# Gates and first products moved into the attentions' steps in a two-block transformer kernel

## The diff under test

Latent layer: the Silu of each gate is taken as soon as its product is out, in the memory attention's steps, ahead of its trip to DRAM. The last gate's product is run between the first head's latent products, on a slab moved in the weight stream, and its gate never leaves the chip. The accumulator slots of maxima and latent products change places. Inside the heads' steps VectorE multiplies each finished tile with its gate straight from `ot`, ScalarE makes the high part and VectorE the low part; tile 5, the last pair's, is left for the end and comes last in the output projection's order. The attention's output of this layer no longer goes through DRAM, but for the two memory tiles. Second layer: the forget product follows the memory queries, both queries are scaled before either is split, and each of 17 memory steps may hold a part of the first pair's q, k, v products on TensorE and an operation of the forget chain on ScalarE or VectorE. Memory scores use slot 0, the forget products slot 1.

```diff
+    MEM_STEPS, MEM_SLOT, FOX_SLOT = 16, 0, 1
+    B_PARTS = {1 + 4 * i + j: (piece, 2 * j, 2 * j + 2) for i, piece in enumerate(("q", "k", "v")) for j in range(4)}
+    B_PARTS[14] = ("vt", 0, 8)
+    B_ACT = {1: "shift", 2: "abs", 3: "exp", 4: "ln", 9: "q", 10: "k", 15: "vt", 16: "v"}
+    B_DVE_FIRST = {1: "ones", 5: "out q", 7: "ones v", 9: "out k", 10: "bias row low", 11: "key row", 12: "low q", 13: "out v",
+                   16: "other key row"}
+    B_DVE_LAST = {5: "log", 6: "scan", 7: "high", 8: "low", 9: "bias row", 10: "key base", 11: "bias", 13: "low k"}
...
+    A_ORDER = (0, 1, 2, 3, 4, 7, 6, 5)
+    Y_STEPS = {MLA_LAST + i: m for i, m in ((0, 0), (1, 1), (2, 2), (4, 3), (5, 4), (7, 7), (9, 6))}
+    G_STEPS = {2 * N_HT * (p + 1) + AV_LAG + 2: p for p in range(MLA_HEADS // 2 - 1)}
+    G_STEPS.update({MLA_LAST - 2: 7, MLA_LAST - 1: 6})
... TensorE, memory attention of the second layer
+            for step in range(MEM_STEPS + 1):
+                if step < MEM_STEPS:
+                    scores(step)
+                if step > 0:
+                    g = turn(step - 1)
+                if step in B_PARTS:
+                    fox_part(*B_PARTS[step], 0)
+                if step > 0:
+                    values(step - 1, g)
... TensorE, entry of the latent heads
-        for k in range(3):
+        evacuated(w6)
+        latent_q(0, 0)
+        norm_row(S)
+        for k in (1, 2):
             latent_q(0, k)
+        sl = slab()
+        w7, slot = work()
+
+        t.fresh = False
+        last_gate(sl, slot, range(5))
         latent_kv(0)
+        t.fresh = True
+        last_gate(sl, slot, range(5, KT)).then_inc(work_done, 1)
         latent_vt(0)
+        evacuated(w7)
... TensorE, output projection of the latent layer
             if two:
-                pe.matmul(aux[:, 0, 0:8], zero_r[:, :].bitcast(F32), ones[:, 0:8], start=True, stop=True,
-                          skip_group_check=True).then_inc(slab_begun, 1)
-                two_products(y_h, y_l, ready)
+                two_products(y_h, y_l, ready, order=A_ORDER)
... TensorE, second layer
-        memory_attention(1, with_late_sums(norm_tiles(KT), 4))
-        product(range(KT), hh, hl)
+        two_products(hh, hl, with_late_sums(norm_tiles(KT), 4), between=lambda: norm_row(S))
+        product(range(KT), hh, hl)
+
+        for w in (t.now("work") - 2, t.now("work") - 1):
+            evacuated(w)
+        memory_attention_beside_fox()
...
-        for piece in ("q", "k", "v", "vt"):
-            fox_part(piece, 0, KT, 0)
... ScalarE
+        def gate_with_silu(m, w, dst):
+
+            evacuated(w)
+            act.activation(dst, dst, ACT.Silu).then_inc(silu_ready, 1)
+            if m < KT - 1:
+                act.wait_ge(silu_ready, m + 1)
+                act.dma_start(spill_gate[m], dst).then_inc(gate_out[m % 2], 16)
...
+                    if m > 0:
+                        gate_with_silu(m - 1, gate_works[m - 1], gt[(m - 1) % 2][:, :])
+                        act.preload_act_table_set("natural_log_exp_and_others")
...
+        def y_high(m):
+            act.wait_ge(g_made, G_ORDER.index(m) + 1)
+            copy(y_h[:, m, :], gate_t[:, m, :]).then_inc(high_ready, 1)
... VectorE, in and after the latent heads' steps
+            dve.tensor_tensor(gate_t[:, m, :], gate_t[:, m, :], o, ALU.mult).then_inc(g_made, 1)
...
+            low(y_l[:, m, :], gate_t[:, m, :], y_h[:, m, :]).then_inc(tile_split, 1)
...
+            if step in G_STEPS:
+                gated(G_STEPS[step])
+            if step - 1 in Y_STEPS:
+                y_low(Y_STEPS[step - 1])
+        gated(5)
+        y_low(5)
... VectorE, memory attention of the second layer
+            for step in range(MEM_STEPS + 1):
+                if step < MEM_STEPS:
+                    maximum(step, 0)
+                    maximum(step, 1)
+                if step in B_DVE_FIRST:
+                    extra(B_DVE_FIRST[step])
+                if step > 0:
+                    g = t.take("pt")
+                    dve.wait_ge(pth_ready, t.next(pth_ready))
+                    low(pt_l[g % 2][:, :], aux[:, g % 2, :], pt_h[g % 2][:, :]).then_inc(ptl_ready, 1)
+                if step < MEM_STEPS:
+                    normed(step, 0)
+                    normed(step, 1)
+                if step in B_DVE_LAST:
+                    extra(B_DVE_LAST[step])
```

More of the change, by code:

```diff
@@ L235, in program @@
     go = [at(22 + i, f"go{i}", [P, S], F32) for i in range(4)]
+    mem_o = [at(13 + i, f"mem_o{i}", [P, S], F32) for i in range(2)]
     ps = ctx.enter_context(nc.psum_tensor("ps", [P, 2, S], F32))
@@ L476, in product, with two_products @@
             return w
-        def two_products(rh, rl, ready, begun=True, between=None, lead=0):
+        def two_products(rh, rl, ready, begun=True, between=None, lead=0, order=tuple(range(KT))):
             if not lead:
@@ L869, in attend, with memory_attention @@
                         turned.append(turn(before, j + 2))
[L871 to L877, removed]
-                   P, lambda c: N_MEM, False)
+        def memory_attention():
+            attend(4, MEMORY, lambda piece, group: product(range(KT), hh, hl),
+                   lambda h: [q[:, h % 2, :] for q in pads[h // 2]], lambda h: (km_h[0][:, h // 2, :], km_l[0][:, h // 2, :]),
+                   lambda h, kb: (vm_h[0][:, kb, h * 64:h * 64 + 64], vm_l[0][:, kb, h * 64:h * 64 + 64]),
+                   P, lambda c: N_MEM, False)
@@ new lines, in memory_attention_beside_fox, with scores, turn, values @@
+        def memory_attention_beside_fox():
+            def scores(n):
+                h, c = divmod(n, 4)
+                for qi in range(2):
+                    if n > 0:
+                        pe.wait_ge(ms_free, 2 * n - 1 + qi)
+                    q0 = c * 256 + qi * P
+                    (qh, ql), (kh, kl) = [q[:, h % 2, q0:q0 + P] for q in pads[h // 2]], (km_h[1], km_l[1])
+                    for j, (l, r) in enumerate(((qh, kh), (qh, kl), (ql, kh))):
+                        m = pe.matmul(ps[:, MEM_SLOT, qi * HALF:qi * HALF + N_MEM], l, r[:, h // 2, :], start=(j == 0), stop=(j == 2),
+                                      skip_group_check=True)
+                    m.then_inc(ms_done, 1)
+            def turn(n):
+                pe.wait_ge(pn_ready, t.next(pn_ready, 2))
+                g = t.take("pt")
+                pe.wait_ge(ptl_ready, g - 1)
+                for kb in range(2):
+                    for qi in range(2):
+                        m = pe.transpose(aux[:, g % 2, kb * 256 + qi * P:kb * 256 + (qi + 1) * P],
+                                         prob[n % 2][qi][:, kb * P:(kb + 1) * P], ident)
+                m.then_inc(pt_done, 1)
+                return g
+            def values(n, g):
+                h, o = n // 4, t.take("oa")
+                pe.wait_ge(oa_taken, o - 1)
+                pe.wait_ge(ptl_ready, g + 1)
+                for kb in range(2):
+                    vh, vl_ = [v[1][:, kb, h * 64:h * 64 + 64] for v in (vm_h, vm_l)]
+                    for i, (l, r) in enumerate(((vh, pt_h), (vl_, pt_h), (vh, pt_l))):
+                        m = pe.matmul(ob[0:64, o % 2, 0:256], l, r[g % 2][:, kb * 256:(kb + 1) * 256],
+                                      start=(kb == 0 and i == 0), stop=(kb == 1 and i == 2), skip_group_check=True)
+                m.then_inc(oa_done, 1)
+            for step in range(MEM_STEPS + 1):
[7 more added lines that the diff above has]
+                    values(step - 1, g)
@@ L900, in _ @@
         readyq, readykv = norm_tiles(3), norm_tiles(2)
-        product(range(KT), hh, hl, ready=lambda i: norm_row(S) if i == 1 else None)
-        tile_sums(2, S, 1)
-        product(range(KT), hh, hl, ready=lambda i: norm_row(S) if i == 2 else None)
+        w6 = product(range(KT), hh, hl, ready=lambda i: norm_row(S) if i == 1 else None)
+        tile_sums(2, S, 1, slab_next=True)
         state = {}
-        for w in (t.now("work") - 2, t.now("work") - 1):
-            evacuated(w)
+        assert w6 % 2 == LATENT
         neg_q = neg_r[:, 0, 0:P]
@@ L1444, in piece_out @@
                 else:
[L1445 to L1457, removed]
-        def gates_from_dram():
-            for i in range(2):
-                act.wait_ge(gate_out[i], 8 * t.now("gates"))
-            act.dma_start(gate_t[:, :, :], spill_gate.rearrange("k p s -> p k s")).then_inc(gate_in, 16)
@@ L1465, in gates_and_output, with memory_attention_beside_fox, exponential @@
-        def gates_and_output(gates_here):
+                    m = int(piece[4:])
+                    gate_works[m] = t.take("work")
+                    if m > 0:
+                        gate_with_silu(m - 1, gate_works[m - 1], gt[(m - 1) % 2][:, :])
+                        act.preload_act_table_set("natural_log_exp_and_others")
+            attend(4, MEMORY, piece_out, lambda c: N_MEM, lambda pair: MAIN_TILES + pair, mem_ot)
+            gate_with_silu(4, gate_works[4], gt[0][:, :])
```

(185 more changed lines are left out.)

234 lines of the change are left out of this document (124 added, 110 removed).

## What the kernel has to compute

```python
x = first_block(x, ...)               # another block; untouched by the change
# second block, sequence 1024, width 1024, all float32
mem_n = rms_norm_2(mem, mem_norm)     # 256 memory tokens
for i in range(2):
    hn = rms_norm_2(h, norm_pre[i])
    k_m, v_m = split(mem_n @ w_mem_kv[i])
    if i == 0:                        # "a": 12 heads with latent q, k, v
        c_q, c_kv, k_r, q_m, gate = split_cols(hn @ w_in_a, [384, 256, 32, 256, 1024])
        main = mla_mixer(c_q, c_kv, k_r, pos, q_norm, kv_norm, w_q_up_a, w_kv_up_a)
    else:                             # "b": 12 heads with forget gates
        q, k, v, f_logit, q_m, gate = split_cols(hn @ w_in_b, [768, 768, 768, 12, 256, 1024])
        main = fox_mixer(q, k, v, f_logit, b_f)     # adds cumsum(log_sigmoid(f_logit + b_f)) to the logits
    mem_out = memory_attention(q_m, k_m, v_m)       # 4 heads of 64
    y = concat([main, mem_out]) * silu(gate)
    h = h + rms_norm_2(y @ w_out[i], norm_post[i])
```

## Baseline

| what | us |
|---|---|
| profiled execution's own time | 3444.66 |
| its span | 3442.8 |
| TensorE busy | 3104.0 (90%) |
| VectorE busy | 1800.2 (52%) |
| ScalarE busy | 1166.4 (34%) |
| GpSimd busy | 1085.0 (32%) |

### One profiled run, no edit

The page is one execution under the profiler, slowest core; times in us unless marked ns, Lnnn a source line. Parts: engine busy times, 40 slices in busy tenths (PEclk is TensorE's granted clock), DMA queues, the critical chain, the costliest instruction groups (busy, mean ns, idle before and its releaser), DMA issues.

```text
span 3442.8 us, 36874 instructions
## 1 busy us (share of the span) xinstructions
PE 3104.0 (90%) x14570; PEld 2559.8 (74%) x14570; DVE 1800.2 (52%) x1828; ACT 1166.4 (34%) x1859; POOL 1085.0 (32%) x426
## 2 busy tenths in 40 slices
PE   5888799999989999999988898899978689999997
PEld 4666568887878888888776777688867567777786
DVE  5888943112252434444676345677744546666533
ACT  2666720001131000000332112577744425445511
POOL 2111034444424444444434432111122022121152
PEclk9999999999999999999998898999999899999998
DMA  2000021111201111111112111100031110000131
GB/s 95 19 25 31 19 92 49 49 49 65 76 25 49 49 49 49 49 49 49 49 49 86 56 68 59 74 32 25 31 128 43 54 33 31 25 31 25 63 109 67
DMA packets 44571, 178.99 MB, mean 52 GB/s; under 512 B 4672, under 2 KB 5696, under 8 KB 43392
## 3 DMA queue, kind: packets, MB, share of 16 engines
q1 hardware_dynamic: 32976, 119.89, 11.0%
q10 hardware_dynamic: 11440, 56.89, 4.2%
HBM read 147.40 MB, written 29.36 MB: 51 GB/s over the span
## 4 chain that ended last, share of the span: by engine, by line
PE 71%; DVE 12%; issue 10%; ACT 5%; POOL 1%; DMA 1%; SPq 0%; ACTq 0%; DVEq 0%; POOLq 0%
PE ps L463 47%; PE ps L1063 5%; PE aux L976 3%; PE ps L915 3%; PE ps L960 2%; PE ps L627 2%; PE ob L995 1%; PE ob L527 1%; PE ob L998 1%; PE ob L996 1%; PE aux L978 1%; PE aux L656 1%; PE ps L647 1%; DVE eb L1874 1%; DVE pw_l L1731 1%
## 5 line engine op out<-in xcount | busy, mean ns | idle before, releaser
L420 POOL TENSOR_TENSOR wh<-raw,con 128x1024 fp32r<-128x1024 f32 x211 | 511.2, 2423 | 2297.9 <-PE ps L463 1212.5
L422 POOL TENSOR_TENSOR wl<-raw,wh 128x1024 fp32r<-128x1024 f32 x211 | 573.6, 2718 | 16.6
L463 PE MATMUL ps<-hh,wh 128*128 128x512 f32 x1568 | 494.1, 397 | 29.6 <-POOL wl L422 10.5
L463 PE MATMUL ps<-hl,wh 128*128 128x512 f32 x1568 | 489.7, 394 | 0.0
L463 PE MATMUL ps<-hh,wl 128*128 128x512 f32 x1568 | 488.8, 393 | 0.0
L463 PEld LDWEIGHTS ps<-hh,wh 128*128 128x128 f32 x1568 | 297.6, 191 | 94.9 <-issue 18.0
L463 PEld LDWEIGHTS ps<-hl,wh 128*128 128x128 f32 x1568 | 299.2, 191 | 63.6
L463 PEld LDWEIGHTS ps<-hh,wl 128*128 128x128 f32 x1568 | 298.6, 190 | 63.1
L1731 DVE TENSOR_TENSOR px_l<-px,px_h 128x512 fp32r<-128x512 f32 (+3 forms) x288 | 213.7, 744 | 104.6 <-ACT px_h L1594 102.5
L1972 DVE TENSOR_TENSOR y_t<-y_t,ps 128x1024 f32<-128x1024 f32 x120 | 146.4, 1220 | 174.6 <-PE ps L463 174.6
L1300 ACT ACTIVATE ff<-fr 128x1024 f32<-128x1024 f32 x32 | 34.0, 1061 | 552.9 <-DVE fr L1961 552.9
(11 more groups left out here) (381 smaller groups left out, 6237.5 us busy)
## 6 DMA issues: line engine op xcount, KB each, us to landing
raw<-wall SPq DMA_DIRECT2D x211, 512.0 KB, 3.5
spill_x<-x_t ACTq DMA_DIRECT2D x2, 4096.0 KB, 12.0
go<-spill_out ACTq DMA_DIRECT2D x16, 512.0 KB, 5.7
xold_t<-spill_x ACTq DMA_DIRECT2D x2, 4096.0 KB, 15.4
spill_out<-ot ACTq DMA_DIRECT2D x14, 512.0 KB, 2.6
x_t<-xt SPq DMA_DIRECT2D x8, 512.0 KB, 9.0
spill_o<-op ACTq DMA_DIRECT2D x4, 1024.0 KB, 3.9
o_all<-spill_o ACTq DMA_DIRECT2D x2, 2048.0 KB, 13.5
```

Of the source, the lines that this page charges most:

```text
L420: pool.tensor_tensor(wh[:, s, :, :], raw[:, s, :, :], ones.unsqueeze(1).broadcast_to([P, KT, P]), ALU.mult).then_inc(w_high, 1)
L422: pool.tensor_tensor(wl[:, s, :, :], raw[:, s, :, :], wh[:, s, :, :].bitcast(F32), ALU.subtract).then_inc(w_split, 1)
L463: m = pe.matmul(ps[:, w, a:b], lw[:, sl, k, :], r[:, i, a:b], start=(i == 0 and j == 0), stop=(i == len(ks) - 1 and j == 2))
```

## Expected

The matrix engine, 90% busy or more inside both main attentions, idles at three seams; 11 + 18 + 33 - 4 = 58 us go there, giving 3382 us, range 3362 to 3404.

## Timing with the edit

Run time went down by 1.8%.

The changed kernel takes 3380.84 us (3380.58 to 3383.32, 4 runs), the kernel before 3442.99 us (3439.65 to 3448.19, 4 runs): a ratio of 0.982, 95% interval 0.9803 to 0.9837, so 62 us less. The forecast was 3382 us, in a range of 3362 to 3404.

A forecast was written before the change was run, and what follows sets the result against it.

The forecast's parts named there:

- The second layer: First memory maximum to the forget attention's first steps, 125.8 us: products and forget chain in memory steps save 33 us.
- the 5.5 assumed: Second layer: length in us taken for each of the twelve memory steps that get 12 more matmuls.
- the forecast 88: Second layer's memory stretch after the change: twelve steps at 5.5 us and five at 4.5, 88 us.
- the forecast 2: Second layer: the forget product, moved into the idle time ahead, starts the memory 2 us later.
- the full-speed rate of 0.234 us per matmul: Price used for tensor work, from 48 matmuls that took 11.21 us.
- The latent exit: Between two weight splits, 40.8 us for 22.4 us of products: operands ready early, about 18 us go.
- The latent entry: Gate product to first scores, 33.4 us with about 16 of work: last gate covers most waits, about 11 us go.
- what the latent heads pay: Cost of added Silu table switches and the multiplications inside the latent attention: 4 us against the gains.
- The way to a slower kernel: VectorE and ScalarE queues delayed, 3 us per memory step, half per latent step: 123 us, about 3501 us; slower 0.03.
- the seams: Latent entry, latent exit and second layer, where the matrix engine is not 90% busy: 11, 18 and 33 us.

## Looking back

### Why the prediction was right, and which step of it was not

The forecast was 3382 us. The kernel became 62 us faster (3442.99 to 3380.84 us) because three stretches in which TensorE waited for chains on VectorE and ScalarE now hold work, and the largest is the second layer's memory attention with what surrounds it. From the second layer's row of norms to the forget attention's first maximum it went from 142.5 to 104.1 us. With only the products and the softplus chain put back behind the memory steps, the kernel took 3409.58 us and that stretch 128.3 us: 24.2 us are what rides in the steps; 14.2 us are left for the forget product and the queries' scaling ahead of them, which were not taken apart.

- **The second layer, forecast at 33 us, measured 38.5.** The reason held: the steps had room on TensorE. Steps with a part of a product took 4.6 to 5.4 us where GpSimd split no slab and 6.1 to 6.3 where it did, 5.4 on average for the 5.5 assumed. First memory maximum to first forget maximum took 84.1 us for the forecast 88; the memory started 4.5 us later than before, for the forecast 2. What the forecast did not see is that the parts need each other. With the softplus chain alone put back behind the steps the kernel took 3401.12 us, and TensorE stood 18.2 us waiting for it; products in the steps without the chain are worth 2.8 us of the stretch. The chain without the products was not run; a wait of 6.3 us for it, in the trace with nothing riding, says that it too would have brought little.
- **A better granted clock, and not filled time, is a part of the gain there.** For the same work TensorE was busy 94.7 us before and 83.8 after, at a mean of 0.86 and 0.94 of full clock. That is 10.9 of the 38.5 us, and it hangs on the idle stretches: where TensorE had 3.9 us of work in 15 us, the clock fell to 0.61 and stayed at 0.54 for the next 15. The forecast priced all work at the full-speed rate of 0.234 us per matmul, and so had this in its sum without saying it.
- **The latent exit, forecast at 18 us, measured 20.2, with half of the reason missing.** The forecast named the operands, which waited for gates, Silu and trips through DRAM. They bring 11.5 us. With the second output slab's weight split put back behind the heads the kernel took 3389.36 us and the exit 29.9 us instead of 21.2: the early weight split, which the changed kernel allows from the last head's first transposition on, brings the other 8.7. It does so only behind ready operands, since in the kernel before that split had ended 8.6 us ahead of the first product. Splitting the tiles themselves in the last head's steps is not needed: with that put behind the head the time was 3383.47 us, 62.4 us under the kernel before on the same chip, where the changed kernel is 62.2 under it.
- **The latent entry, forecast at 11 us, measured 10.5 to the first scores, mainly for the reason given.** The forecast said that the last gate fills the waits between the latent products. TensorE's idle time from the rope table to the first scores went from 13.1 to 4.3 us, 8.7 of the 10.5; the other 1.8 are its work at a better pace. With that gate put back ahead of the latent products the idle time was 10.5 us, so the gate's place is 6.1 of the 8.7. The other 2.6 fit the rest of the change at the entry, VectorE's queue above all: a copy and two memsets that stood ahead of the first rope product moved into the first head's steps, and the latent key product's wait went from 5.6 us to 1.4 with the gate put back. That these moves are the cause is read from the rows; they were not undone alone. In the 33.4 us that the forecast looked at TensorE was busy 21.6 us, not the 16 that it reckoned, so it took the waits for 17 us where they were 11.8. That the total meets the forecast so closely is luck, as kernels with this same entry took 44.9 to 48.2 us for it, by the clock that they were granted.
- **The term that was mis-sized is what the latent heads pay: 4 us forecast, 11.3 measured.** 3.8 us of it lie in the first head (2.1 to 3.7 in the other kernels that share its steps), 0.6 in the ten heads between and 6.9 in the last. So even at the least it is more than twice the forecast. The forecast spread the price over ScalarE's table switches and the multiplications with the gates. The multiplications cost next to nothing: with the early weight split and the tiles' splits taken out of the last head, and the multiplications kept, it took 38.5 us, 38.1 before. The switches, in the latent layer's memory attention, did not lengthen it: between its two stores pass 59.6 us, 61.2 before. The price is VectorE held up at two places where its queue is on the path. In the last head the early weight split and the tiles' splits hold it, as their removal shows. In the first head it is read from the rows alone: the copy that moved there from the entry takes 2.76 us beside a weight split, and TensorE waits 2.4 us for the maximum behind it.

```profile
2169.46 2.76 DVE L2459 CAST ka_l<-ka_l 64x1024 fp32r<-64x1024 f32 x1
2173.38 1.17 PE L1026 MATMUL ps<-ka_h,qa_h 128*128 128x512 f32 x2 [2.38 <-DVE small L2396]
```

The way to a slower kernel that the forecast named, half a microsecond in each latent step, did not come: the ten heads between paid 0.6 us together.

By stretches the seams give 10.5 + 20.2 + 38.5 less 11.3 and 1.8 of other differences, 56 us, where the forecast had 58; the profiled kernel was 5.3 us ahead already before the first of them, most of it scatter. The terms missed in both directions, and that the time came out within 2 us is luck; the forecast took its 58 us off 3440, while 62 off 3443 were measured.

### What to carry to other kernels

Before filling an idle stretch, list everything that its first instruction waits for: at the exit the operands were half of it, and the early split of the next weights, once the operands were ready, the other half. When two chains of work fill one gap, try them together, since one alone can leave the other's wait in place (the products alone brought 2.8 of 24.2 us). Compare idle time, and not only length, where the granted clock differs between traces. Work moved into a dense stage is cheap where the receiving queue has slack (the middle heads paid 0.6 us) and dear at the places where that queue is waited for, which are the first and the last round.

### What the runs showed of the hardware

Two kinds of VectorE operation between SBUF tiles, the scaling of a tile and the subtraction of two tiles, are held up when they meet a weight split on GpSimd. In the changed kernel's memory steps scaling a 128x256 tile takes 0.35 us at the median, and here it lasts until GpSimd's operation ends:

```profile
2696.15 2.39 POOL L440 TENSOR_TENSOR wh<-raw,con 128x1024 fp32r<-128x1024 f32 x1 [16.52 <-PE ps L1143]
2696.15 2.54 DVE L2270 TENSOR_SCALAR prob<-prob,small 128x256 f32<-128x256 f32 x1
2698.62 2.38 POOL L442 TENSOR_TENSOR wl<-raw,wh 128x1024 fp32r<-128x1024 f32 x1
2698.80 2.35 DVE L2270 TENSOR_SCALAR prob<-prob,small 128x256 f32<-128x256 f32 x1
```

while a low part that reads one operand from PSUM keeps its time in the middle of a split (2674.77 to 2677.18):

```profile
2675.51 0.69 DVE L1870 TENSOR_TENSOR pt_l<-aux,pt_h 128x512 fp32r<-128x512 f32 x1
```

Taking the split away undid it: the last head's key low part, two SBUF inputs, took 3.38 us beside it and 1.21 us with the split moved behind the heads. The Trainium skill, "SBUF — State Buffer", section "Who interferes with whom", says that VectorE and GpSimd share one pair of SBUF ports under an exclusive lock, taken by VectorE's operations in two-port modes or with two SBUF inputs while the GpSimd operation reads SBUF, and that the one that issues second is blocked until the first ends. The traces agree: 2.54 us beside 0.35, 3.38 beside 1.21, and 0.69 in either case with an operand in PSUM.

A wait of some microseconds can be paid again in the clock. After the 6.4 us pause at the exit with the late weight split the next 10 us had a granted clock of 0.72; without the pause it stayed at 1.00, and the same pair of products took 21.0 us instead of 23.6 up to the next slab's split. It is not so each time: in the last latent head the changed kernel kept 1.00 behind a wait of 3.21 us, and the kernel with the gate ahead of the latent products fell to 0.58 behind one of 3.25.
